# Hybrid decoder step on eight cores: other orders for the scan, memory and attention stage, and six PSUM banks behind the last state

**Trace summary.** The page is one execution under the profiler, slowest core; times in us unless marked ns, Lnnn a source line. Parts: engine busy times, 40 slices in busy tenths (PEclk is TensorE's granted clock), DMA queues, the critical chain, the costliest instruction groups (busy, mean ns, idle before and its releaser), DMA issues.

```text
span 970.6 us, 19288 instructions; the slowest of 8 cores (960.0 to 970.6 us)
## 1 busy us (share of the span) xinstructions
PE 885.5 (91%) x6856; PEld 481.6 (50%) x6856; DVE 578.4 (60%) x984; ACT 514.0 (53%) x882; POOL 161.9 (17%) x192
## 2 busy tenths in 40 slices
...
GB/s 213 207 85 88 55 2 44 74 30 181 48 2 33 67 2 45 1 45 2 23 23 45 22 55 128 118 82 67 119 167 216 98 199 238 220 214 234 209 141 54
DMA packets 101576, 94.54 MB, mean 97 GB/s; under 512 B 6114, under 2 KB 83714, under 8 KB 101484
## 3 DMA queue, kind: packets, MB, share of 16 engines
...
...
## 4 chain that ended last, share of the span: by engine, by line
PE 64%; DMA 16%; DVE 8%; issue 5%; ACT 4%; SPq 1%; POOL 0%; DVEq 0%; ACTq 0%; POOLq 0%
PE pp L747 22%; PE pp L911 11%; PE pp L1159 8%; DMA o_ssm_s<-ar 6%; PE pp L975 4%; DMA ring<-w_in 3%; DMA o_ssm_s<-mix 3%; DMA ar<-c_utri_s 2%; DMA o_mk<-mix 2%; PE pp L877 2%; PE pp L1067 1%; DVE ar L1301 1%; PE pp L923 1%; PE pp L939 1%; PE pp L853 1%
## 5 line engine op out<-in xcount | busy, mean ns | idle before, releaser
L747 PE MATMUL pp<-hn,ring 128*128 128x512 bf16 (+1 forms) x1120 | 230.2, 358 | 9.8 <-ACT hn L1846 4.2
L747 PEld LDWEIGHTS pp<-hn,ring 128*128 128x128 bf16 x1120 | 97.0, 99 | 113.7 <-issue 17.4
L911 PE MATMUL pp<-hn,ring 128*128 128x512 bf16 (+1 forms) x640 | 124.6, 342 | 4.3 <-DVE mix L1546 1.8
L1357 DVE SCALAR_TENSOR_TENSOR mix<-pp,ar,mix 128x509 f32<-128x509 f32 (+1 forms) x144 | 97.4, 738 | 19.6 <-ACT mix L1856 19.1
L1159 PE MATMUL pp<-hn,mix 128*128 128x512 bf16 (+1 forms) x420 | 96.2, 381 | 0.0
L1713 DVE TENSOR_TENSOR ar<-pp,ar 128x512 f32<-128x512 f32 (+1 forms) x34 | 23.2, 690 | 115.8 <-PE pp L1159 105.6
L577 POOL TENSOR_TENSOR ar<-ar 128x1 f32<-128x1 f32 (+1 forms) x53 | 37.5, 708 | 308.8 <-DVE ar L1720 137.1
L911 PEld LDWEIGHTS pp<-hn,ring 128*128 128x128 bf16 x640 | 53.3, 98 | 60.5 <-issue 8.5
L1159 PE MATMUL pp<-ring,mix 128*128 128x512 bf16 (+1 forms) x300 | 74.7, 399 | 3.6 <-DVE mix L1822 3.6
L1159 PEld LDWEIGHTS pp<-hn,mix 128*128 128x128 bf16 (+1 forms) x420 | 41.8, 99 | 50.3 <-issue 1.9
L975 PE MATMUL pp<-ring,hn 128*128 128x512 bf16 (+1 forms) x272 | 61.5, 383 | 0.0
...
## 6 DMA issues: line engine op xcount, KB each, us to landing
...
```

The source lines that it names most:

```text
L747: ins = e.matmul(bank(b)[:, 0:n], w[:, k, (c % 2) * 128:(c % 2) * 128 + 128], hnT[:, k, lo:lo + n], start=k == 0, stop=k == 7)
L911: ins = e.matmul(bank(b)[:, 0:n], w[:, k, (c % 2) * 128:(c % 2) * 128 + 128], hnT[:, k, lo:lo + n], start=k == 0, stop=k == 7)
L1357: e.scalar_tensor_tensor(to, row[:, 0:509 + kk] if q == 0 else row[:, kk:kk + 509], cwc[:, c, 1 + kk:2 + kk], to, ALU.mult, ALU.add).then_ ...
```

**Old kernel.**

| | before |
|---|---|
| median of 3 runs | 971.83 us (968.74 to 1073.57) |
| span of the profiled execution, slowest core | 970.6 us |
| TensorE busy (matmul) | 885.5 us, 91% |
| VectorE busy | 578.4 us, 60% |
| ScalarE busy | 514.0 us, 53% |
| chain that ended last | TensorE 64%, DMA 16%, VectorE 8%, issue 5%, ScalarE 4% |
| mixed stage | from 209 us to about 516 us, first set-up of the gating at 522.74 us |

**Reference program.**

```python
def hybrid_layer(x, conv_state, ssm_state, mem_k, mem_v, ...):
    hn = rmsnorm(x, norm_g)
    proj = jnp.einsum('btd,de->bte', hn, w_in)
    gm_uv, gm_gate, ssm_z, ssm_xbc, ssm_dt, mem_q, mem_gate = jnp.split(proj, SPLIT_POINTS, axis=-1)
    a_out, v_rows = gmlp_branch(gm_uv, ...)            # layer norm of v, 128x128 mixing, times u
    a_out = a_out * jax.nn.silu(gm_gate)
    b_out, ssm_new, conv_new = mamba2_branch(ssm_z, ssm_xbc, ssm_dt, ...)
    c_out = memory_branch(mem_q, mem_gate, mem_k, mem_v)
    y = x + jnp.einsum('bte,ed->btd', jnp.concatenate([a_out, b_out, c_out], axis=-1), w_out)
    return y, ssm_new, conv_new, v_rows

# mamba2_branch: per chunk of 128 rows, 2 groups of 8 heads (16 chunks x 2 groups = 32 steps n)
    cb = einsum('bclgn,bcsgn->bclsg', cm, bm)
    y_diag = einsum('bclsg,bclsgk,bcsgkp->bclgkp', cb, decay, xdt)
    chunk_states = einsum('bclgn,bclgk,bclgkp->bcgkpn', bm, to_end, xdt)
    h = h * d_c + s_c                                  # carried from chunk to chunk
    y_off = einsum('bclgn,bcgkpn,bclgk->bclgkp', cm, h_prev, exp(acum))

# memory_branch: 4 heads x 256, 256 memory tokens
    s = einsum('bthd,bmhd->bhtm', q, mem_k) * (MEM_HEAD_DIM ** -0.5)
    o = einsum('bhtm,bmhd->bthd', softmax(s), mem_v)
    return o * silu(gate)
```

**Change tried.** The four lists get other orders of the same pieces. The last use of the weight block z 3 is now read from TensorE's list. From the last state of the second group (piece f.1) on, the banks that projections, turned shares, values of the attention, the group norm and the v halves take in turn are 2 to 7 instead of 2 and 3 for the one and 4 to 7 for the v halves; the scores keep banks 0 and 1. The lists are cut to parts of each; the rest of the diff is whole.

```diff
     PE_SCAN = pieces("""
-        F.0 R.0 z.3 F.1 z.4 mka.0.0 mkb.0.0 mka.0.1 L.0 mkb.0.1 mka.1.0 R.1 mkb.1.0 Y.0 P.0 L.1 mka.1.1 P.1 mkb.1.1 R.2 Y.1 kT.0 L.2 F.2 kT.1 mva.0.0 mvb.0.0
-        mva.0.1 P.2 R.3 mvb.0.1 Y.2 F.3 L.3 R.4 P.3 Y.3 F.4 L.4 mva.1.0 F.5 mvb.1.0 R.5 Y.4 P.4 qa.1.0 L.5 F.6 qb.1.0 qs.1.4 qa.1.1 R.6 Y.5 P.5 qb.1.1 L.6 P.6
-        qa.2.2 qb.2.2 R.7 F.7 qa.2.0 Y.6 L.7 P.7 qb.2.0 qa.1.3 R.8 F.8 qb.1.3 Y.7 L.8 F.9 qa.3.1 qb.3.1 R.9 Y.8 P.8 qa.2.3 L.9 P.9 qb.2.3 qa.3.0 R.10 F.10
...
-        ga.6.1 gb.6.1 ga.7.1 gb.7.1 S.3.0 ga.5.2 gb.5.2 gs.5.4 L.29 P.29 T.2.2 N.1.0 F.30 Y.29 A.2.2.0 A.2.2.1 R.30 S.3.1 ga.6.2 gb.6.2 ga.7.2 gb.7.2 L.30
-        P.30 B.1.0 R.31 T.2.3 L.31 F.31 A.2.3.0 A.2.3.1 Y.30 S.3.2 ga.6.3 gb.6.3 ga.7.3 gb.7.3 T.3.0 P.31 N.1.1 A.3.0.0 Y.31 A.3.0.1 f.0 T.3.1 S.3.3 B.1.1 f.1
-        v.0 A.3.1.0 v.1 v.2 A.3.1.1 T.3.2 v.3 A.3.2.0 A.3.2.1 v.4 T.3.3 N.1.2 v.5 A.3.3.0 A.3.3.1 v.6 B.1.2 N.1.3 v.7 B.1.3
+        F.0 R.0 z.4 z.3 F.1 mka.0.1 L.0 mka.1.1 mkb.0.1 mkb.1.1 mka.0.0 R.1 mkb.0.0 Y.0 kT.0 P.0 mka.1.0 L.1 mva.0.1 mkb.1.0 mva.0.0 R.2 P.1 kT.1 F.2 L.2
+        mvb.0.1 mvb.0.0 mva.1.0 Y.1 P.2 mva.1.1 R.3 F.3 mvb.1.1 qa.0.2 qa.1.0 L.3 Y.2 P.3 qb.0.2 R.4 mvb.1.0 qb.1.0 Y.3 F.4 qa.1.3 qa.0.3 qb.1.3 L.4 qa.0.1
+        qb.0.3 R.5 P.4 qa.2.3 Y.4 F.5 L.5 qb.0.1 P.5 qs.1.4 qa.3.2 R.6 Y.5 F.6 qa.1.1 L.6 qb.1.1 qb.2.3 qb.3.2 qs.0.4 R.7 P.6 qs.2.4 qs.3.4 qa.0.0 qa.2.1
+        L.7 F.7 qb.0.0 Y.6 qa.3.1 P.7 R.8 Y.7 F.8 L.8 qa.3.3 qa.2.0 P.8 R.9 qb.2.0 Y.8 F.9 L.9 qb.3.1 qb.2.1 R.10 P.9 Y.9 L.10 F.10 qa.2.2 R.11 qa.3.0 P.10
+        qb.3.0 Y.10 F.11 L.11 qb.3.3 qb.2.2 P.11 qa.1.2 R.12 qb.1.2 F.12 L.12 Y.11 P.12 R.13 F.13 L.13 Y.12 P.13 R.14 F.14 L.14 Y.13 P.14 R.15 F.15 L.15
+        Y.14 P.15 R.16 F.16 N.0.0 Y.15 L.16 ga.0.0 B.0.0 gb.0.0 R.17 N.0.1 P.16 Y.16 L.17 S.0.0 F.17 qs.7.4 qa.5.2 R.18 qb.5.2 P.17 ga.1.3 S.0.1 F.18 L.18
...
+        L.21 qa.6.3 F.21 qa.5.0 Y.20 P.21 qb.6.3 R.22 qb.5.0 qs.4.4 F.22 Y.21 L.22 T.0.0 B.0.2 S.0.2 qa.6.2 R.23 qb.6.2 P.22 Y.22 N.0.3 L.23 qa.7.1 F.23
+        qb.7.1 qa.6.1 R.24 qb.6.1 B.0.3 L.24 qa.7.0 Y.23 P.23 R.25 ga.1.0 F.24 gb.1.0 qb.7.0 L.25 qa.6.0 P.24 qb.6.0 A.0.0.0 Y.24 F.25 A.0.0.1 R.26 qa.5.1
...
+        qb.7.3 L.31 N.1.0 Y.30 P.31 A.0.2.0 A.0.2.1 Y.31 T.0.3 f.0 gs.1.4 S.1.1 f.1 A.0.3.1 gs.0.4 ga.3.3 gs.5.4 gb.3.3 qa.4.3 B.1.0 qb.4.3 N.1.1 gs.3.4
+        qa.5.3 gs.2.4 gs.4.4 qb.5.3 ga.2.2 ga.3.2 gb.2.2 gb.3.2 B.1.1 A.0.3.0 N.1.2 T.1.0 ga.2.3 S.1.2 gb.2.3 A.1.0.0 ga.3.0 gs.7.4 gb.3.0 gs.6.4 ga.3.1
+        A.1.0.1 gb.3.1 T.1.1 ga.5.0 S.1.3 gb.5.0 ga.4.0 A.1.1.1 gb.4.0 B.1.2 A.1.1.0 ga.5.1 ga.4.1 gb.5.1 gb.4.1 T.1.2 v.2 S.2.0 A.1.2.1 N.1.3 v.4 v.6
+        A.1.2.0 ga.5.2 T.1.3 gb.5.2 v.0 A.1.3.1 S.2.1 B.1.3 A.1.3.0 ga.4.2 ga.4.3 gb.4.2 T.2.0 gb.4.3 S.2.2 A.2.0.0 A.2.0.1 ga.6.0 T.2.1 gb.6.0 ga.7.0 S.2.3
+        A.2.1.1 A.2.1.0 gb.7.0 ga.5.3 T.2.2 gb.5.3 S.3.0 ga.7.1 A.2.2.1 A.2.2.0 gb.7.1 ga.6.2 T.2.3 gb.6.2 S.3.1 A.2.3.0 A.2.3.1 ga.7.2 T.3.0 gb.7.2 ga.6.1
+        S.3.2 A.3.0.0 A.3.0.1 gb.6.1 ga.6.3 T.3.1 gb.6.3 v.3 S.3.3 A.3.1.0 A.3.1.1 v.1 T.3.2 ga.7.3 v.7 A.3.2.1 A.3.2.0 gb.7.3 T.3.3 v.5 A.3.3.1 A.3.3.0
         """)
...
     DVE_SCAN = pieces("""
-        d.0 D.0 D.1 mk.0.0 E.0 mk.0.1 C.0 mk.1.0 E.1 h.0 Z.0 C.1 d.1 mk.1.1 h.1 Z.1 E.2 d.2 D.2 mv.0.0 C.2 h.2 mv.0.1 E.3 Z.2 d.3 D.3 C.3 h.3 E.4 Z.3 d.4 D.4
...
-        E.31 O.2.3.0 O.2.3.1 W.3.1 M.3.2 Z.30 mg.6.3 D.31 mg.7.3 d.31 C.31 m.1.1 h.31 O.3.0.0 Z.31 O.3.0.1 W.3.2 M.3.3 N.1.1.0 O.3.1.0 N.1.1.1 W.3.3 O.3.1.1
-        O.3.2.0 O.3.2.1 m.1.2 O.3.3.0 O.3.3.1 N.1.2.0 m.1.3 N.1.2.1 N.1.3.0 N.1.3.1
+        d.0 D.0 E.0 D.1 C.0 mk.0.1 mk.1.1 mk.0.0 E.1 Z.0 h.0 d.1 C.1 mk.1.0 h.1 E.2 d.2 D.2 mv.0.1 C.2 mv.0.0 Z.1 h.2 d.3 E.3 mv.1.1 D.3 Z.2 C.3 h.3 mv.1.0
...
+        O.2.0.0 W.2.2 M.2.3 mg.6.0 O.2.1.0 O.2.1.1 W.2.3 mg.7.0 M.3.0 mg.5.3 O.2.2.0 O.2.2.1 W.3.0 mg.7.1 mg.6.2 M.3.1 O.2.3.0 O.2.3.1 W.3.1 M.3.2 mg.7.2
+        O.3.0.0 O.3.0.1 W.3.2 mg.6.1 mg.6.3 M.3.3 O.3.1.1 O.3.1.0 W.3.3 O.3.2.1 O.3.2.0 mg.7.3 O.3.3.1 O.3.3.0
         """)
...
     POOL_SCAN = pieces("""
-        w.11 w.12 w.13 w.14 w.15 w.16 w.17 w.18 w.19 pow.0.0 moved w.20 pow.0.1 w.21 pow.0.2 w.22 w.23 pow.0.3 w.24 w.25 w.26 pow.1.0 pow.1.1 pow.1.2 pow.1.3
+        w.11 w.12 w.13 w.14 w.15 w.16 w.17 w.18 w.19 w.21 w.20 pow.0.0 moved pow.0.1 pow.0.2 pow.0.3 w.25 pow.1.0 w.22 pow.1.1 w.23 pow.1.2 w.24 pow.1.3
+        w.26
         """)
 
     V_EARLY = 8
 
     LAST_USE = {}
     for name, *at in PE_SCAN:
+        if name == "z":
+            LAST_USE[("z", 3)] = ("proj", "z", 7, at[0])
         if name[:2] in ("mk", "mv"):
             LAST_USE[(name[:2], 2 * at[0] + "ab".index(name[2]))] = ("mem", name[:2], at[0], at[1], "ab".index(name[2]))
         if name in ("qb", "qs"):
@@ -913,7 +917,7 @@
                 ins.then_inc(*P.mark("proj", kind, c, q))
 
         def scores(h, q):
-            free[0] = HIGH
+            free[0] = HIGH if free[0] == PROJ else free[0]
             b = take(LOW, ("s", h, q), (A, ("attn", h, q, "exp")), n=2)
             for cc in range(2):
                 pe.wait_ge(*A.at("proj", "q", 2 * h + cc, q))
@@ -925,7 +929,7 @@
             ins.then_inc(*P.mark("attn", h, q, "s"))
 
         def turn(h, q):
-            b = take(HIGH, ("pT", h, q), (A, ("attn", h, q, "pT")))
+            b = take(free[0], ("pT", h, q), (A, ("attn", h, q, "pT")))
             pe.wait_ge(*D.at("attn", h, q, "p"))
             for j in range(4):
                 for mt in range(2):
@@ -934,7 +938,7 @@
 
         def attend(h, q, cc):
             pe.wait_ge(*A.at("attn", h, q, "pT"))
-            b = take(HIGH, ("o", h, q, cc), (D, ("attn", h, q, "m", cc)))
+            b = take(free[0], ("o", h, q, cc), (D, ("attn", h, q, "m", cc)))
             for mt in range(2):
                 ins = e.matmul(bank(b), v_tm[:, mt, (2 * h + cc) * 128:(2 * h + cc + 1) * 128], pTb[:, mt * 512:(mt + 1) * 512], start=mt == 0, stop=mt == 1)
             ins.then_inc(*P.mark("attn", h, q, "o", cc))
@@ -956,11 +960,13 @@
                 ins = e.matmul(bank(b)[:, i * 128:(i + 1) * 128], st[:, 64 + i:65 + i].to_broadcast([128, 128]), ident_f[:, :], start=True, stop=True)
             ins.then_inc(*P.mark("ynorm", g, q, "spread"))
 
-        V4 = (4, 5, 6, 7)
+        V4, SIX = (4, 5, 6, 7), (2, 3, 4, 5, 6, 7)
 
         def last_state(g):
+            if g == 1:
+                free[0] = SIX
             pe.wait_ge(*D.at("ssd", 15 + 16 * g, "hT"))
-            b = take(V4, ("final", g), (A, ("ssd", "final", g)))
+            b = take(V4 if g == 0 else free[0], ("final", g), (A, ("ssd", "final", g)))
             for a in range(4):
                 ins = e.transpose(bank(b)[:, a * 128:(a + 1) * 128], hT[:, g * 512 + a * 128:g * 512 + (a + 1) * 128], ident_f[:, :])
             ins.then_inc(*P.mark("ssd", "final", g))
@@ -1012,7 +1018,7 @@
             elif name == "f":
                 last_state(*at)
             elif name == "v":
-                v_half(*at, V4)
+                v_half(*at, SIX)
 
         def gmlp_setup(part):
             if part == 0:
@@ -1041,7 +1047,7 @@
         for k in range(17):
             for half in range(2):
                 if 2 * k + half >= V_EARLY:
-                    v_half(2 * k + half, V4 if k < 7 else SEVEN)
+                    v_half(2 * k + half, SIX if k < 7 else SEVEN)
             if k in (5, 7, 9):
                 gmlp_setup((k - 5) // 2)
 
```

More of the change, by code:

```diff
@@ L339, in build @@
[L339 to L346, removed]
@@ L347, in build @@
-        ga.3.3 gb.3.3 qa.6.3 qb.6.3 S.2.0 qs.7.4 gs.7.4 P.23 Y.23 ga.3.1 gb.3.1 ga.4.1 gb.4.1 F.24 A.1.1.1 R.25 T.1.2 ga.4.0 gb.4.0 A.1.2.0 P.24 Y.24 L.25
-        S.2.1 F.25 R.26 A.1.2.1 ga.4.2 gb.4.2 T.1.3 P.25 L.26 Y.25 A.1.3.0 A.1.3.1 F.26 ga.4.3 gb.4.3 gs.4.4 S.2.2 F.27 R.27 T.2.0 ga.5.1 gb.5.1 L.27 A.2.0.0
-        Y.26 S.2.3 P.26 R.28 ga.6.0 gb.6.0 ga.5.0 gb.5.0 P.27 Y.27 ga.5.3 A.2.0.1 gb.5.3 F.28 L.28 ga.7.0 gb.7.0 T.2.1 P.28 Y.28 R.29 F.29 A.2.1.0 A.2.1.1
-        ga.6.1 gb.6.1 ga.7.1 gb.7.1 S.3.0 ga.5.2 gb.5.2 gs.5.4 L.29 P.29 T.2.2 N.1.0 F.30 Y.29 A.2.2.0 A.2.2.1 R.30 S.3.1 ga.6.2 gb.6.2 ga.7.2 gb.7.2 L.30
@@ new lines, in build @@
+        Y.17 gb.1.3 qa.4.0 P.18 qb.4.0 R.19 Y.18 F.19 qs.5.4 L.19 ga.0.3 B.0.1 P.19 R.20 gb.0.3 Y.19 F.20 L.20 N.0.2 ga.0.1 R.21 gb.0.1 qa.7.2 P.20 qb.7.2
+        L.21 qa.6.3 F.21 qa.5.0 Y.20 P.21 qb.6.3 R.22 qb.5.0 qs.4.4 F.22 Y.21 L.22 T.0.0 B.0.2 S.0.2 qa.6.2 R.23 qb.6.2 P.22 Y.22 N.0.3 L.23 qa.7.1 F.23
+        qb.7.1 qa.6.1 R.24 qb.6.1 B.0.3 L.24 qa.7.0 Y.23 P.23 R.25 ga.1.0 F.24 gb.1.0 qb.7.0 L.25 qa.6.0 P.24 qb.6.0 A.0.0.0 Y.24 F.25 A.0.0.1 R.26 qa.5.1
+        T.0.1 P.25 qb.5.1 Y.25 F.26 S.0.3 L.26 A.0.1.0 P.26 qa.4.1 ga.1.1 qb.4.1 F.27 gb.1.1 R.27 Y.26 A.0.1.1 P.27 ga.1.2 L.27 ga.2.0 gb.1.2 R.28 F.28 Y.27
@@ new lines, in build @@
+        L.28 gb.2.0 P.28 T.0.2 R.29 Y.28 F.29 S.1.0 L.29 qs.6.4 qa.4.2 P.29 R.30 qb.4.2 Y.29 F.30 ga.2.1 L.30 gb.2.1 P.30 ga.0.2 R.31 gb.0.2 qa.7.3 F.31
```

(11 more changed lines are left out.)

30 lines of the change are left out of this document (20 added, 10 removed).

**Predicted.** The prediction took TensorE to bound the stage from 209 to 560 us, busy 327 of 351 us. Its terms, -4 -2 -4 -3 +7 +1 = -5 us, passed on in full, gave 967 us, with a range of 957 to 977 us.

**Effect.** Slower: a run takes 1.2% more time than it did.

The kernel became slower by 1.2%: 984.1 us against 971.83 us in the median, ratio 1.012 with a 95% interval of 1.0096 to 1.0145. By the rule of 2% that counts as the same, but the difference is clear of noise. On another chip the same pair gave 983.2 us against 975.54 us, ratio 1.0084 (1.0057 to 1.0111). The longest times (1054.87 us here) come from disturbed executions, which the ratios leave out.

The account below looks back on a forecast made before the run.

Parts of the forecast that it names:

- TensorE bounds the stage, and the change can only win from its idle time: From 209 to 560 us: TensorE is busy 327 of 351 us, so any win must come from its 24 us idle.
- More work between the first chunks takes 4 us off the 5.6 us of waits: At the scan's start, before the exponent rows (L841): more work between the first chunks shortens the 5.6 us by 4 us.
- Steps 12 to 16 without projections cost 1.4 us each, 7 us: Chunks 12 to 16: VectorE's 4.2 us a chunk against TensorE's 2.8 adds about 1.4 us of waiting each, 7 us.
- Layer norm starts sooner, so 4 of the 5.0 us before the gating's set-up come back, and 2 us of clock: Behind 518 us: earlier layer norm and masking (L1600) win 4 of 5.0 us waited before L1028, plus 2 us of lowered clock.
- Six banks save 3 us of short waits: Between 245 and 518 us: six PSUM banks take some 3 us off the short waits making up 11.7 us of idle time.
- Weights that come close to their use, 1 us: Weights for the memory values now come close to their use, costing 1 us more.
- The strongest other way: Thin chunks let the granted clock fall and matmuls run at its lower level; with later weights, 980 us; no separate chance given.

**Why the prediction was wrong.**

The prediction was 967 us, a gain of 5 us, within 957 to 977; the time was 984.1 us, 1.2% over before. The main cause: the new order of the first sixteen scan steps. With it alone, and everything behind it as before, the kernel took 9.2 us more in the mean over the eight cores' spans, the core mean (ratio 1.0095, 1.0063 to 1.0128), where the whole change takes 6.4 us more on the same scale, each beside before on its own chip. The order pulls memory keys, values and q projections forward to the first twelve steps, where they meet waits, and leaves none for steps 12 to 15; TensorE's idle time in these sixteen steps was 12.9 us with it alone, 12.8 us in the changed kernel and 6.3 us before.

- *TensorE bounds the stage, and the change can only win from its idle time.* This held, but the reverse was left out: it can also add idle time. From the first scan step to the last gate projection it went from 26.8 to 30.0 us, and time at the lower of TensorE's two clock levels (1.2 for 2.4 GHz) from 11.5 to 15.8 us.
- *More work between the first chunks takes 4 us off the 5.6 us of waits.* This is the step that failed most, by some 7 us: 1.7 us of idle time and about 1.2 us of clock were lost where 4 us were to be won. It misread the wait: of the 5.6 us before the exponent rows, 4.2 us stood behind a ScalarE copy of memory keys that waited for a store to free one of two staging buffers, and more work for TensorE does not make a store land sooner. The named wait did shrink, from 5.6 to 1.6 us. But idle time of steps 0 to 3 rose from 5.7 to 7.4 us and the lower clock's time from 2.4 to 4.7. In the new order ScalarE's third copy of keys stood 6.63 us for such a store, and TensorE 3.9 us behind it for the bank (one core's trace; 1.6 to 3.9 us on all eight). ScalarE's waits for the key stores grew from 3.2 to 6.8 us before to 6.2 to 10.4 us (the eight cores). Steps 0 to 3 in the new order, with the rest as before, cost 7.9 us, known to about 1.3 us.
- *Steps 12 to 16 without projections cost 1.4 us each, 7 us.* That such steps leave TensorE waiting was right: 4.4 us of idle time in steps 12 to 15, 1.1 us a step, against 0.2 before. Step 16 idled 1.5 us, but it had idled 2.5 before, so over the five steps 3.2 us were lost and not 7. The reason was wrong in part. It took VectorE's 4.2 us a step against TensorE's 2.8. A step did last 4.2 us, but by luck: VectorE's six operations overlap and fill 3.7 us of it, and TensorE was busy 3.15, not 2.8. What sets the pace, by the trace, is the round trip between TensorE and ScalarE: exponent rows, exponential, lift, second exponential, and only then the next rows in the same two PSUM banks, 4.31 us in all. A kernel with one projection in each of those steps still idled 4.8 us, as TensorE waited for ScalarE's exponential within each step. With only steps 4 to 15 new the kernel took 5.9 us more; 4.7 us at the lower clock followed there behind step 15, where before had 0.4 and the changed kernel has 1.3 (3.0 in a second profile).
- *Layer norm starts sooner, so 4 of the 5.0 us before the gating's set-up come back, and 2 us of clock.* The wait became 4.5 us in the mean over the cores, so 0.5 us came back and not 4: with the clock, this term was off by some 5 us. VectorE's own list did end sooner against TensorE's last attention product, but so did TensorE's: two v halves that stood behind that product now stand ahead of it. VectorE needed 17.8 us from its first layer norm to the operation on the set-up's data that TensorE waits for (L1600) before (518.9 to 536.7 us), and 17.8 us after (527.2 to 545.0 us); its backlog had not changed. Time at the lower clock there stayed, 6.8 and 6.4 us.
- *Six banks save 3 us of short waits.* From step 16 to the set-up the idle time fell by 1.4 us, and from there to the last v tile by 1.9 us. The whole change costs 2.8 us less than its first half alone, known to about 1 us; with the second half alone new, the core mean was 969.2 us against 968.0, no gain that shows. Banks and orders could not be separated here: with six banks the old order waits in a circle, TensorE for a bank that VectorE frees only after TensorE's later products, and the new order does the same with the old banks.
- *Weights that come close to their use, 1 us.* In the changed kernel TensorE waits for no weight block between 210 and 620 us, on any core; the waits for the key stores come ahead of it. With six table loads taken out, the waits for weights came up, 4.7 and 4.2 us on core 3, and ate what the loads gave back.
- Not in the prediction: eight more table loads on ScalarE, 10.3 us of its time. The Trainium skill, ScalarE activation tables: per-element evaluation and per-set limits, section "What a function is on this engine", puts functions of different sets one load of 1283 ns apart; the trace agrees at 1.28 us. But they were not the cause: six of them out gave nothing back (7.2 us over before), and two put into the old front cost 0.5 us by the core mean.
- The strongest other way, thin steps that let the clock fall, with late weights, at 980 us, came near the time, but by luck: the granted clock was 1.00 in the thin steps, and the weights were not late in the changed kernel. It named neither the wait behind the key stores nor the round trip.

Left open: in the first set of runs of the changed kernel the slowest core stood 9.7 us over the core mean, against 5 to 7.5 us in all other sets; its second set had 6.7. I take it for chance, but it is part of why the first ratio is 1.012 and the second 1.0084. That the key stores make the front's waits, before and after, was read from the traces; no kernel took them away. Why two parts of the new order cost more apart than together is not known either.
